# Recurrent block of a two-layer decoder: roots, exponentials, scans and output pairs in another order

## The chip, the cores and the metric

The kernel runs on one core of a Trainium2 chip. The metric is the device time of one execution in microseconds, given as the median of several runs.

## The reference, cut to what matters

Layer 0 is attention and a dense SwiGLU. Layer 1, where the change acts, is the recurrent block below and an expert SwiGLU (2 of 8 experts for each of 256 tokens). All is float32.

```python
def rglru_block(h, w_in, conv_w, conv_b, ga_w, ga_b, gx_w, gx_b, lam_param, w_out):
    gate_br, x_br = jnp.split(h @ w_in, 2, axis=-1)          # 1024 -> 1280 + 1280
    gate_br = jax.nn.gelu(gate_br)
    xc = conv_b + sum(xp[:, j:j + S] * conv_w[j] for j in range(CONV_WIDTH))
    r = jax.nn.sigmoid(block_diagonal(xc, ga_w) + ga_b)
    i = jax.nn.sigmoid(block_diagonal(xc, gx_w) + gx_b)
    log_a = -LRU_C * r * jax.nn.softplus(-lam_param)
    a = jnp.exp(log_a)
    mult = jnp.sqrt(-jnp.expm1(2.0 * log_a))
    b = mult * (i * xc)
    _, hs = lax.associative_scan(_lin_combine, (a, b), axis=1)   # h[t] = a[t] h[t-1] + b[t]
    return (hs * gate_br) @ w_out
```

## The kernel before

Weights come in pieces of 1 MB. ScalarE copies each piece rounded to a high part (`hi_upto`), VectorE subtracts to get the low part (`lo_upto`), and TensorE makes three matmuls for each product (high x high, low x high, high x low). In the recurrent block the 1280 channels are 10 blocks of 128 channels x 256 tokens; pieces P_IN to P_IN+4 give the branch of the recurrence, P_IN+5 to P_IN+9 the gate branch (two channel blocks each), and P_OUT to P_OUT+4 the output projection (two channel blocks each, all accumulating in four PSUM banks). The square root of 1 - a^2 is made as (1 + a) times the square root of a negated tanh. Each engine runs its own list in order, and semaphores tie them: an output piece needs its low part (`lo_ready`) and the low part of its pair of y blocks (`yl_ok`), and the last gate piece reuses the PSUM bank of the first (`gelu_ok`). A piece can be rounded only once the matmuls have left the piece that held its slot before; the buffers have four slots. After the output projection come residual, norm and routing, and then the experts, whose weight loads begin once `y_ok` frees the space of the recurrence.

Of the kernel before, what the change touches and what calls it, by code (L numbers as in the profile page):

```python
# [8 lines left out]
F32 = mybir.dt.float32  # L9
# [3 lines left out]
ALU = mybir.AluOpType  # L13
ACT = mybir.ActivationFunctionType
# [14 lines left out]
def build_trunk(nc, x, norm_mix, norm_ffn, norm_final, rel_bias, w_qkv, w_o, lq1, lk1, lq2, lk2, subln,  # L29
# [12 lines left out]
    RB = R // P  # L42
# [51 lines left out]
    P_IN = len(static)  # L94
    static += [cols8(w_in[0], R + 256 * j) for j in range(RB // 2)]
    static += [cols8(w_in[0], 256 * j) for j in range(RB // 2)]
    P_OUT = len(static)
# [64 lines left out]
    with ExitStack() as ctx:  # L162
# [36 lines left out]
        decay2 = small[:, 360:360 + RB]  # L199
# [50 lines left out]
        ix = work[:, 2560:5120].rearrange("p (n t) -> p n t", n=RB)  # L250
        ra = work[:, 5120:7680].rearrange("p (n t) -> p n t", n=RB)
        gate = work[:, 0:2560].rearrange("p (n t) -> p n t", n=RB)
# [60 lines left out]
        a_ok = sem("a_ok")  # L313
# [20 lines left out]
        @block.sync  # L334
        def _(sp):
            for b in range(NB):
                sp.dma_start(xres[:, b, :], x[0, b * P:(b + 1) * P, :]).then_inc(in_x[b], 16)
            sp.dma_start(gain[:, :], norm_mix[0:1, :].to_broadcast([P, D])).then_inc(in_gain, 16)

            def load(n, src, uses=0):  # L340

                if n >= WR:
                    sp.wait_ge(lo_ready, uses * PASS + (n - land_back(n) + 1))
                dst = land(n)[:, 0:src.shape[1] * src.shape[2]]
                sp.dma_start(dst.rearrange("p (c n) -> p c n", c=src.shape[1]), src).then_inc(landed[land_slot(n)], 16)

            for n in range(WR):
                load(n, static[n])
            for n in range(WR, P_MOE):
                if n == P_IN - 3:  # L350
                    sp.wait_ge(on_ready, 2)
                    sp.dma_start(gain[:, :], norm_ffn[1:2, :].to_broadcast([P, D])).then_inc(in_gain, 16)
                    sp.dma_start(wga, ga_w[0].rearrange("n d e -> d n e")).then_inc(in_lru, 16)
                    sp.dma_start(wgx, gx_w[0].rearrange("n d e -> d n e")).then_inc(in_lru, 16)
                load(n, static[n])

            sp.wait_ge(y_ok, 2)
            with nc.sync.Fori(0, E) as p:
                for j, src in enumerate(expert_pieces(p)):
                    load(P_MOE + j, src, uses=p)  # L360
            sp.wait_ge(hn_ready, 5)
            sp.dma_start(gain[:, :], norm_final.rearrange("(a n) -> a n", a=1).to_broadcast([P, D])).then_inc(in_gain, 16)
            sp.wait_ge(route_ok, 1)
            total = nc.sync.value_load(passes.bitcast(I32), min_val=E, max_val=E + XP)
            with nc.sync.If(total > E):
                with nc.sync.Fori(E, total) as p:
                    e = nc.sync.value_load(small[0:1, bass.ds(p + (312 - E), 1)].bitcast(I32), min_val=0,
                                           max_val=E - 1)
                    for j, src in enumerate(expert_pieces(e)):
                        load(P_MOE + j, src, uses=p)  # L370
            sp.wait_ge(rows_in_x, total * 16 + (INIT - 16))
            sp.dma_start(xres[:, :, :], x_rows[0:S, :].rearrange("(b p) n -> p b n", p=P)).then_inc(x_back, 16)
            for b in range(NB):
                sp.wait_ge(hn_ready, 6 + b)
                sp.dma_start(out[0, b * P:(b + 1) * P, :], hn[:, b, :]).then_inc(out_done, 16)
            sp.wait_ge(out_done, 16 * NB)
# [77 lines left out]
        def _(act):  # L454
# [6 lines left out]
            def hi_upto(n):  # L461

                while done[0] <= n:
                    k = done[0]
                    act.wait_ge(landed[land_slot(k)], 16 * landings(k))
                    if k >= half_back(k):
                        act.wait_ge(piece_used, k - half_back(k) + 1)
                    copy(w_hi[:, half_slot(k), :], land(k)).then_inc(hi_ready, 1)
                    done[0] += 1
# [163 lines left out]
            def recurrence_gates(j):  # L633
                act.wait_ge(ri_ps, j + 1)
                if j:
                    act.wait_ge(ix_ok, j)
                else:
                    act.wait_ge(decay_in, 2)
                for m in range(2):
                    b = 2 * j + m  # L640
                    nc.scalar.activation(ig[:, m, :], ps[:, 3, 256 * m:256 * m + 256], ACT.Sigmoid,
                                         bias=gxb[:, b:b + 1]).then_inc(ri_ok, 1)
                    nc.scalar.activation(ra[:, b, :], ps[:, 2, 256 * m:256 * m + 256], ACT.Sigmoid,
                                         bias=gab[:, b:b + 1]).then_inc(act_link, 1)
                    links[0] += 1
                act.wait_ge(act_link, links[0])
                for m in range(2):
                    b = 2 * j + m
                    nc.scalar.activation(rt[:, b, :], ra[:, b, :], ACT.Tanh,
                                         scale=decay[:, b:b + 1]).then_inc(t_ok, 1)  # L650
# [9 lines left out]
                hi_upto(P_IN + j + 3)  # L660
            hi_upto(P_IN + RB // 2 + 3)
            recurrence_gates(RB // 2 - 1)
            act.wait_ge(t_ok, RB)
            for b in range(RB):
                nc.scalar.activation(ra[:, b, :], ra[:, b, :], ACT.Exp, scale=decay2[:, b:b + 1]).then_inc(a_ok, 1)  # L665
            for g in range(2):
                n0, n1 = g * RB // 2, (g + 1) * RB // 2
                nc.scalar.activation(hs[:, n0:n1, :], rt[:, n0:n1, :], ACT.Sqrt, scale=-1.0).then_inc(sqt_ok, 1)
            act.wait_ge(sqt_ok, 2)
            for j in range(RB // 2):  # L670
                act.wait_ge(piece_used, P_IN + RB // 2 + j + 1)
                nc.scalar.activation(gate[:, 2 * j:2 * j + 2, :], ps[:, GATE_BANKS[j], :].rearrange("p (n t) -> p n t", n=2),
                                     ACT.Gelu_apprx_tanh).then_inc(gelu_ok, 1)
                hi_upto(P_IN + RB // 2 + j + 3)
            for j in range(RB // 2):
                act.wait_ge(y_ok, j + 1)
                copy(yT_hi[:, 2 * j:2 * j + 2, :], gate[:, 2 * j:2 * j + 2, :]).then_inc(yh_ok, 1)
                hi_upto(P_OUT + j + 2)


            hi_upto(P_MOE)
# [94 lines left out]
        def _(dve):  # L776
# [4 lines left out]
            def link(ins):  # L781
                links[0] += 1
                ins.then_inc(dve_link, 1)
                dve.wait_ge(dve_link, links[0])

            def lo_upto(n):

                while done[0] <= n:
                    k = done[0]
                    dve.wait_ge(hi_ready, k + 1)  # L790
                    V.tensor_tensor(w_lo[:, half_slot(k), :], land(k), w_hi[:, half_slot(k), :].bitcast(F32),  # L791
                                    ALU.subtract).then_inc(lo_ready, 1)
                    done[0] += 1
# [269 lines left out]
            lo_upto(P_IN + RB // 2 + 2)  # L1063
            dve.wait_ge(xc_ok, RB // 2)
            times(RB // 2 - 1)
            lo_upto(P_IN + RB // 2 + 3)
            dve.wait_ge(a_ok, RB)

            for g in range(2):
                n0, n1 = g * RB // 2, (g + 1) * RB // 2  # L1070
                dve.wait_ge(sqt_ok, g + 1)
                link(V.scalar_tensor_tensor(hs[:, n0:n1, :], ra[:, n0:n1, :], 1.0, hs[:, n0:n1, :], ALU.add, ALU.mult))
                link(V.tensor_tensor(ix[:, n0:n1, :], ix[:, n0:n1, :], hs[:, n0:n1, :], ALU.mult))
                for n in range(n0, n1):
                    V.tensor_tensor_scan(hs[:, n, :], ra[:, n, :], ix[:, n, :], 0.0, ALU.mult,  # L1075
                                         ALU.add).then_inc(dve_link, 1)
                    links[0] += 1
                lo_upto(P_IN + RB // 2 + 4 + g)
            dve.wait_ge(dve_link, links[0])
            for j in range(RB // 2):  # L1080
                pair = gate[:, 2 * j:2 * j + 2, :]
                dve.wait_ge(gelu_ok, j + 1)
                V.tensor_tensor(pair, pair, hs[:, 2 * j:2 * j + 2, :], ALU.mult).then_inc(y_ok, 1)
                dve.wait_ge(yh_ok, j + 1)
                V.tensor_tensor(yT_lo[:, 2 * j:2 * j + 2, :], pair, yT_hi[:, 2 * j:2 * j + 2, :].bitcast(F32),  # L1085
                                ALU.subtract).then_inc(yl_ok, 1)
                lo_upto(P_OUT + j + 2)
            lo_upto(P_MOE)
            dve.wait_ge(sum_ps, 5)
            add_to_x(2, 0, 0)  # L1090
# [710 lines left out]
```

## Time and profile before

| | before |
|---|---|
| median time of 3 runs | 1444.8 us (1444.45 to 1444.95) |
| profiled execution: own time, span | 1436.59 us, 1434.4 us |
| granted TensorE clock, mean | 0.989 |
| busy TensorE matmul | 1384.4 us (97%) |
| busy VectorE | 1135.2 us (79%) |
| busy ScalarE | 936.4 us (65%) |
| HBM traffic over the span | 305 GB/s |

The profile is of one execution, and its times count from the start of its span. A line of the chain of waits is start, duration and what held the end at that time. A line of the timeline is start, duration, engine, line, operation, and in brackets the idle time before it and what ended that. The stretches view gives for each stretch its length, the busy time of each engine with the number of instructions, the granted TensorE clock (1.00 is 2.4 GHz), the share of DMA time and GB/s. The recurrent block runs from about 344 to 449 us.

### The profile page before, as it was taken

The numbers are of one execution on the slowest core, as the hardware profiler recorded it, in microseconds if no ns is written. First come the engines' busy times: TensorE is split into PE (matmuls) and PEld (weight loads), VectorE is DVE, ScalarE is ACT, GpSimd is POOL, SyncE is SP. The second block draws the span as 40 slices with busy tenths as digits, with TensorE's granted clock in tenths as the row PEclk, the third lists the DMA queues.
The fourth block names the chain that finished last, engine by engine and source line by source line (L and its number), as shares of the span: only waits on it lengthen the run. The fifth ranks groups of instructions, "written<-read, shape, count | busy, mean of one in ns | idle before, by whom it ended". The sixth has DMA issues, their size and how long they took to land.

```text
span 1434.4 us, 18304 instructions
## 1 busy us (share of the span) xinstructions
PE 1384.4 (97%) x6787; PEld 1163.0 (81%) x6787; DVE 1135.2 (79%) x1017; ACT 936.4 (65%) x736; POOL 47.0 (3%) x54
## 2 busy tenths in 40 slices
PE   6997999999989999999999999999999999999996
PEld 5885888888978887888888888888888888888885
DVE  5677544455777899988989889898898988989886
ACT  4554543444765777776777777777677777777774
POOL 3000000000000000000000000000000000000000
PEclk9998999999999999999999999999999999999998
DMA  9424555573437899999999999999999999999991
GB/s 301 162 89 132 183 183 176 192 242 116 147 134 307 317 394 357 384 393 375 360 393 408 337 396 391 353 380 390 374 355 395 408 335 399 393 357 369 400 373 75
DMA packets 147274, 438.42 MB, mean 306 GB/s; under 512 B 7240, under 2 KB 30400, under 8 KB 147232
## 3 DMA queue, kind: packets, MB, share of 16 engines
q1 hardware_dynamic: 143392, 425.49, 78.9%
q0 software_dynamic: 3840, 12.36, 3.0%
q8 instruction: 28, 0.46, 0.1%
q14 instruction: 14, 0.11, 0.0%
HBM read 429.94 MB, written 7.88 MB: 305 GB/s over the span
## 4 chain that ended last, share of the span: by engine, by line
PE 89%; DVE 6%; ACT 2%; DMA 1%; issue 1%; DVEq 0%; SPq 0%; POOL 0%; ACTq 0%; POOLq 0%
PE ps L1316 84%; PE ps L1713 2%; DVE w_lo L1201 1%; DVE w_lo L791 1%; DMA w_ring<-in_attn_w_qkv_dram 1%; DMA work<-rel_scratch 1%; PE ps L1758 0%; PE ps L1584 0%; ACT w_hi L459 0%; DVE work L1075 0%; DVE xt_lo L835 0%; PE ps L1530 0%; PE ps L1645 0%; ACT work L665 0%; DVE hn L821 0%
## 5 line engine op out<-in xcount | busy, mean ns | idle before, releaser
L459 ACT ACTIVATE w_hi<-w_ring 128x2048 fp32r<-128x2048 f32 x256 | 487.4, 1916 | 200.3 <-PE ps L1316 188.7
L1201 DVE TENSOR_TENSOR w_lo<-w_ring,w_hi 128x2048 fp32r<-128x2048 f32 x191 | 433.8, 2287 | 69.1 <-ACT w_hi L459 68.9
L1316 PE MATMUL ps<-w_hi,xt_hi 128*128 128x512 f32 (+1 forms) x1152 | 451.6, 392 | 5.7 <-DVE xt_lo L835 4.6
L1316 PE MATMUL ps<-w_lo,xt_hi 128*128 128x512 f32 (+1 forms) x1152 | 446.6, 388 | 0.0
L1316 PE MATMUL ps<-w_hi,xt_lo 128*128 128x512 f32 (+1 forms) x1152 | 446.3, 387 | 0.0
L1316 PE MATMUL ps<-w_hi,split 128*128 128x512 f32 x1152 | 358.1, 392 | 7.4 <-DVE split L1085 4.1
L459 ACT ACTIVATE w_hi<-work 128x2048 fp32r<-128x2048 f32 x144 | 275.4, 1918 | 114.2 <-PE ps L1316 114.2
L1201 DVE TENSOR_TENSOR w_lo<-work,w_hi 128x2048 fp32r<-128x2048 f32 x141 | 320.8, 2287 | 35.1 <-ACT w_hi L459 34.4
L1316 PEld LDWEIGHTS ps<-w_hi,split 128*128 128x128 f32 x1152 | 215.5, 188 | 55.5 <-issue 7.9
L1316 PEld LDWEIGHTS ps<-w_hi,xt_hi 128*128 128x128 f32 x1152 | 217.4, 189 | 49.9 <-DVE xt_lo L835 5.0
L1316 PEld LDWEIGHTS ps<-w_lo,xt_hi 128*128 128x128 f32 x1152 | 217.1, 188 | 44.8
L1316 PEld LDWEIGHTS ps<-w_hi,xt_lo 128*128 128x128 f32 x1152 | 217.5, 189 | 42.9 <-issue 0.2
L1316 PE MATMUL ps<-w_lo,split 128*128 128x512 f32 x576 | 224.8, 390 | 0.0
L791 DVE TENSOR_TENSOR w_lo<-w_ring,w_hi 128x2048 fp32r<-128x2048 f32 x65 | 147.8, 2287 | 58.3 <-ACT w_hi L459 58.1
L1316 PEld LDWEIGHTS ps<-w_lo,split 128*128 128x128 f32 x576 | 108.5, 188 | 22.8
L1316 PE MATMUL ps<-xt_hi,w_hi 128*128 128x256 f32 x288 | 83.9, 291 | 6.6 <-DVE xt_lo L835 3.4
L1316 PE MATMUL ps<-xt_lo,w_hi 128*128 128x256 f32 x288 | 81.9, 285 | 0.0
L1316 PE MATMUL ps<-xt_hi,w_lo 128*128 128x256 f32 x288 | 81.9, 285 | 0.0
L459 ACT ACTIVATE split<-ps 128x1024 fp32r<-128x1024 f32 (+2 forms) x45 | 36.1, 813 | 68.4 <-PE ps L1530 50.0
L1316 PEld LDWEIGHTS ps<-xt_hi,w_hi 128*128 128x128 f32 x288 | 55.8, 194 | 7.7 <-DVE xt_lo L835 3.5
L1316 PEld LDWEIGHTS ps<-xt_lo,w_hi 128*128 128x128 f32 x288 | 55.8, 194 | 0.1
L1316 PEld LDWEIGHTS ps<-xt_hi,w_lo 128*128 128x128 f32 x288 | 55.7, 193 | 0.0
(264 smaller groups left out, 691.3 us busy)
## 6 DMA issues: line engine op xcount, KB each, us to landing
w_ring<-in_moe_w_up_dram SPq DMA_DIRECT2D x72, 1024.0 KB, 8.6
w_ring<-in_moe_w_down_dram SPq DMA_DIRECT2D x72, 1024.0 KB, 6.4
work<-in_moe_w_gate_dram SPq DMA_DIRECT2D x64, 1024.0 KB, 7.7
w_ring<-in_moe_w_gate_dram SPq DMA_DIRECT2D x48, 1024.0 KB, 7.2
work<-in_moe_w_up_dram SPq DMA_DIRECT2D x40, 1024.0 KB, 8.4
work<-in_moe_w_down_dram SPq DMA_DIRECT2D x40, 1024.0 KB, 6.2
w_ring<-in_attn_w_qkv_dram SPq DMA_DIRECT2D x12, 1024.0 KB, 8.5
w_ring<-in_ffn_w_gate_dram SPq DMA_DIRECT2D x11, 1024.0 KB, 5.1
```

Of the source, the lines that this page charges most:

```text
L459: return nc.scalar.activation(out, in_, ACT.Copy)
L791: V.tensor_tensor(w_lo[:, half_slot(k), :], land(k), w_hi[:, half_slot(k), :].bitcast(F32), ALU.subtract).then_inc(lo_ready, 1)
L1201: V.tensor_tensor(w_lo[:, half_slot(n), :], land(n), w_hi[:, half_slot(n), :].bitcast(F32), ALU.subtract).then_inc(lo_ready, 1)
L1316: ins = T.matmul(acc, stationary, moving, start=start and k == 0, stop=stop and k == 2)
L1713: ins = T.transpose(ps[:, TB + m // 4, P * (m % 4):P * (m % 4) + P], act_e[:, P * m:P * m + P], ident[:, :])
```

## The change

ScalarE rounds the last gate piece (P_IN+9) ahead of the roots, then makes the two roots, then the ten exponentials, then the gelus. VectorE first multiplies i*xc with both roots, and then, for each half of the channels, multiplies with 1 + a and scans. The first two output pairs are made between the two halves, the other three behind the second. Roundings and low parts of the output pieces are interleaved in another order. The first expert piece is the last one split ahead of the routing in both engines, where before the second was rounded on ScalarE (and its low part made on VectorE) there too. The expert loads wait for three pairs in place of two.

```diff
--- before.py
+++ after.py
@@ -354,7 +354,7 @@
                     sp.dma_start(wgx, gx_w[0].rearrange("n d e -> d n e")).then_inc(in_lru, 16)
                 load(n, static[n])
 
-            sp.wait_ge(y_ok, 2)
+            sp.wait_ge(y_ok, 3)
             with nc.sync.Fori(0, E) as p:
                 for j, src in enumerate(expert_pieces(p)):
                     load(P_MOE + j, src, uses=p)
@@ -660,22 +660,39 @@
                 hi_upto(P_IN + j + 3)
             hi_upto(P_IN + RB // 2 + 3)
             recurrence_gates(RB // 2 - 1)
+            hi_upto(P_IN + RB - 1)
             act.wait_ge(t_ok, RB)
-            for b in range(RB):
-                nc.scalar.activation(ra[:, b, :], ra[:, b, :], ACT.Exp, scale=decay2[:, b:b + 1]).then_inc(a_ok, 1)
             for g in range(2):
                 n0, n1 = g * RB // 2, (g + 1) * RB // 2
                 nc.scalar.activation(hs[:, n0:n1, :], rt[:, n0:n1, :], ACT.Sqrt, scale=-1.0).then_inc(sqt_ok, 1)
+            for b in range(RB):
+                nc.scalar.activation(ra[:, b, :], ra[:, b, :], ACT.Exp, scale=decay2[:, b:b + 1]).then_inc(a_ok, 1)
             act.wait_ge(sqt_ok, 2)
-            for j in range(RB // 2):
+
+            def gelu(j):
                 act.wait_ge(piece_used, P_IN + RB // 2 + j + 1)
                 nc.scalar.activation(gate[:, 2 * j:2 * j + 2, :], ps[:, GATE_BANKS[j], :].rearrange("p (n t) -> p n t", n=2),
                                      ACT.Gelu_apprx_tanh).then_inc(gelu_ok, 1)
-                hi_upto(P_IN + RB // 2 + j + 3)
-            for j in range(RB // 2):
+
+            def y_high(j):
                 act.wait_ge(y_ok, j + 1)
                 copy(yT_hi[:, 2 * j:2 * j + 2, :], gate[:, 2 * j:2 * j + 2, :]).then_inc(yh_ok, 1)
-                hi_upto(P_OUT + j + 2)
+
+            gelu(0)
+            gelu(1)
+            hi_upto(P_OUT)
+            y_high(0)
+            y_high(1)
+            gelu(2)
+            hi_upto(P_OUT + 1)
+            gelu(3)
+            hi_upto(P_OUT + 2)
+            gelu(4)
+            y_high(2)
+            hi_upto(P_OUT + 3)
+            y_high(3)
+            y_high(4)
+            hi_upto(P_OUT + 4)
 
 
             hi_upto(P_MOE)
@@ -1063,28 +1080,48 @@
             lo_upto(P_IN + RB // 2 + 2)
             dve.wait_ge(xc_ok, RB // 2)
             times(RB // 2 - 1)
-            lo_upto(P_IN + RB // 2 + 3)
-            dve.wait_ge(a_ok, RB)
-
-            for g in range(2):
+            lo_upto(P_IN + RB - 1)
+
+            def steps(g):
                 n0, n1 = g * RB // 2, (g + 1) * RB // 2
-                dve.wait_ge(sqt_ok, g + 1)
-                link(V.scalar_tensor_tensor(hs[:, n0:n1, :], ra[:, n0:n1, :], 1.0, hs[:, n0:n1, :], ALU.add, ALU.mult))
-                link(V.tensor_tensor(ix[:, n0:n1, :], ix[:, n0:n1, :], hs[:, n0:n1, :], ALU.mult))
+                dve.wait_ge(a_ok, n1)
+                link(V.scalar_tensor_tensor(ix[:, n0:n1, :], ra[:, n0:n1, :], 1.0, ix[:, n0:n1, :], ALU.add, ALU.mult))
                 for n in range(n0, n1):
                     V.tensor_tensor_scan(hs[:, n, :], ra[:, n, :], ix[:, n, :], 0.0, ALU.mult,
                                          ALU.add).then_inc(dve_link, 1)
                     links[0] += 1
-                lo_upto(P_IN + RB // 2 + 4 + g)
-            dve.wait_ge(dve_link, links[0])
-            for j in range(RB // 2):
+                dve.wait_ge(dve_link, links[0])
+
+            def y_product(j):
                 pair = gate[:, 2 * j:2 * j + 2, :]
                 dve.wait_ge(gelu_ok, j + 1)
                 V.tensor_tensor(pair, pair, hs[:, 2 * j:2 * j + 2, :], ALU.mult).then_inc(y_ok, 1)
+
+            def y_low(j):
                 dve.wait_ge(yh_ok, j + 1)
-                V.tensor_tensor(yT_lo[:, 2 * j:2 * j + 2, :], pair, yT_hi[:, 2 * j:2 * j + 2, :].bitcast(F32),
-                                ALU.subtract).then_inc(yl_ok, 1)
-                lo_upto(P_OUT + j + 2)
+                V.tensor_tensor(yT_lo[:, 2 * j:2 * j + 2, :], gate[:, 2 * j:2 * j + 2, :],
+                                yT_hi[:, 2 * j:2 * j + 2, :].bitcast(F32), ALU.subtract).then_inc(yl_ok, 1)
+
+            for g in range(2):
+                n0, n1 = g * RB // 2, (g + 1) * RB // 2
+                dve.wait_ge(sqt_ok, g + 1)
+                link(V.tensor_tensor(ix[:, n0:n1, :], ix[:, n0:n1, :], hs[:, n0:n1, :], ALU.mult))
+            steps(0)
+            y_product(0)
+            y_product(1)
+            lo_upto(P_OUT)
+            y_low(0)
+            y_low(1)
+            steps(1)
+            lo_upto(P_OUT + 1)
+            y_product(2)
+            lo_upto(P_OUT + 2)
+            y_product(3)
+            y_low(2)
+            y_product(4)
+            lo_upto(P_OUT + 3)
+            y_low(3)
+            y_low(4)
             lo_upto(P_MOE)
             dve.wait_ge(sum_ps, 5)
             add_to_x(2, 0, 0)
```

## Rows read from the trace of the kernel before

**Rows 1.** Chain of waits, 395 to 450 us: start us, us, what

```profile
...
418.80 27.68 PE ps L1316 x114
...
```

**Rows 2.** Timeline of ScalarE, VectorE and TensorE, 398 to 419 us

```profile
...
398.90 2.44 ACT L668 ACTIVATE work<-work 128x1280 f32<-128x1280 f32 x2
...
403.62 1.92 ACT L459 ACTIVATE w_hi<-w_ring 128x2048 fp32r<-128x2048 f32 x1
...
406.28 2.27 DVE L791 TENSOR_TENSOR w_lo<-w_ring,w_hi 128x2048 fp32r<-128x2048 f32 x1
...
408.69 0.35 PE L1316 MATMUL ps<-xt_hi,w_hi 128*128 128x256 f32 x1 [1.94 <-DVE w_lo L791]
...
418.80 1.19 PE L1316 MATMUL ps<-w_hi,split 128*128 128x512 f32 x2 [4.12 <-DVE split L1085]
...
```

**Rows 3.** Stretches of 3 us: busy time by engine, granted clock, DMA share

```profile
...
418.00:421.00 3.00, 2.20 (x5) 1.82 (x6) 3.00 (x3) 0.00 (x0) 0.00 (x0) 0.62 0.83 329
...
427.00:430.00 3.00, 3.00 (x15) 2.46 (x15) 2.30 (x3) 0.86 (x2) 0.00 (x0) 1.00 1.05 401
...
```

## The prediction

> Around the change TensorE is the bound with two holes: it waits 1.94 us for the low part of the last gate piece and 4.12 us for the first output pair, which comes only after both halves of the scans [rows 2]. Behind the second hole the granted clock is 0.62 before it returns to 1.00 [rows 3]. The output matmuls then run without a gap for 27.68 us; at 0.225 us each at the full clock the 114 of them would take 25.65 us, so the fall costs about 2.0 us [rows 1].
>
> The change rounds the last gate piece at about 395 us, when its slot comes free, in place of 403.62 [rows 2], but roots and exponentials follow it, so the first gelu ends near 408.2 instead of 403.2. The last gate piece now waits for that gelu (its PSUM bank): TensorE resumes near 408.2, a gain of only 0.5 us, and ends the piece at 414.0. VectorE ends the first scans near 408.9 and has the first output pair at 413.5, so the 4.12 us hole closes. A new hole opens: the low part of the second output piece stands behind the second scans and is ready near 421.0, while TensorE finishes the first piece at 419.4; 1.6 us lost. The later pieces are ready in time. The 90 remaining matmuls then end at about 441.3 instead of 446.5: 5.2 us gained, with holes no longer than the 1.94 us that left the clock up.
>
> Given back: the second expert piece is no longer split ahead of the routing, which puts 1.92 us of ScalarE and 2.27 us of VectorE [rows 2] into that stretch; I expect some 0.7 us of it on TensorE, at the fifth expert piece. The experts keep the rest: TensorE bounds them.
>
> The strongest way to the other side: the two new holes lengthen and each lowers the clock, and the moved split falls wholly on the routing chain, which would end near 1447.5 us.
>
> I predict 1440.3 us, in a range of 1438.3 to 1442.7; faster by over 0.2% with a chance of 0.79, within 0.2% 0.15, slower 0.06.

## The result and the profile after

| | before | changed |
|---|---|---|
| median of 20 runs each | 1442.01 us (1437.1 to 1446.37) | 1438.9 us (1431.88 to 1441.32) |
| ratio, 95% interval | | 0.997, 0.9957 to 0.9983 |
| profiled execution: own time, span | 1436.59, 1434.4 us | 1434.34, 1432.1 us |
| granted TensorE clock, mean | 0.989 | 0.990 |

The kernel is faster by 0.3%, between 0.17% and 0.43%; the two medians alone differ by 3.1 us, or 0.22%. Both profiled executions were faster than the medians of their kernels, by 5.4 and 4.6 us, so the profiles show where the time of one execution went and not the level of the kernel. The difference of the two spans, 2.3 us, isn't the gain: in the profiled execution of the changed kernel the recurrent block began 2.83 us later, for reasons ahead of the change (the last group of gate sigmoids on ScalarE started at 392.50 us, before at 389.67). Times below are therefore counted from the start of that group in each trace.

| from the last group of gate sigmoids, us | before | changed |
|---|---|---|
| last gate piece starts on TensorE | 19.02 | 18.72 |
| output matmuls end | 56.81 | 52.11 |
| first expert matmul | 74.14 | 69.63 |
| end of the span | 1044.73 | 1039.60 |

Timeline of TensorE in the changed kernel, the two rows with a wait in the recurrent block, which answer to the waits of 1.94 and 4.12 us in [rows 2]:

```profile
411.22 0.38 PE L1353 MATMUL ps<-xt_hi,w_hi 128*128 128x256 f32 x1 [1.63 <-ACT work L674]
423.92 0.70 PE L1353 MATMUL ps<-w_hi,split 128*128 128x512 f32 x2 [1.22 <-DVE w_lo L808]
```

The last gate piece now waits for the first gelu (L674 is the gelu), not for its own low part. The wait ahead of the first output pair is gone: TensorE goes from the last gate piece straight to the first output piece. The second row is new, a wait for the low part of the second output piece.

Chain of waits of the changed kernel from the second gate piece to the output matmuls (start, us, what), which answers to [rows 1]:

```profile
392.32 5.77 PE ps L1353 x48
...
398.16 1.92 ACT w_hi L459
...
400.10 1.28 ACT L667
...
401.39 2.44 ACT work L667 x2
...
405.96 3.30 ACT work L669 x8
...
410.57 1.08 ACT work L674 x2
411.65 1.81 ACT w_hi L459
...
413.49 2.29 DVE w_lo L808
415.78 1.20 DVE split L1102 x2
416.99 1.41 DVE work L1088
...
419.03 2.42 DVE work L1090 x4
...
421.48 2.30 DVE w_lo L808
...
423.92 20.69 PE ps L1353 x90
```

Read backwards it says why TensorE stood at 423.92: the low part made at 421.48 is behind the second half of the scans (L1090), that behind two low parts of pairs (L1102), and the whole chain behind the rounding at 398.16, which ScalarE could begin only when TensorE had left the second gate piece at 398.09 (for this piece the slot of the rounded copy is the one of three pieces before, not of four).

Stretches of the changed kernel (length, busy TensorE, weight loads, VectorE, ScalarE, GpSimd, then granted clock, DMA share, GB/s), which answer to [rows 3]:

```profile
412.00:415.00 3.00, 3.00 (x27) 3.00 (x26) 2.75 (x3) 3.00 (x5) 0.00 (x0) 1.00 0.00 0
...
418.00:421.00 3.00, 3.00 (x15) 2.49 (x14) 2.96 (x6) 1.56 (x2) 0.00 (x0) 1.00 0.71 291
421.00:424.00 3.00, 1.78 (x9) 1.19 (x8) 2.97 (x3) 0.00 (x0) 0.00 (x0) 1.00 0.00 0
```

The clock stays at 1.00 through both waits, where before it was 0.62 behind the long one.

### The profile page after: what moved, and what is told of

It is laid out like the page before. It is cut to its first block, busy times and chain, and to the rows that moved or that the text cites. A ratio compares the mean times of both kernels' runs of the same rounds, so it can differ in the third digit from the quotient of the medians.

```text
span 1432.1 us, 18306 instructions
## 1 busy us (share of the span) xinstructions
PE 1383.4 (97%) x6787; PEld 1162.6 (81%) x6787; DVE 1134.8 (79%) x1017; ACT 936.2 (65%) x736; POOL 48.0 (3%) x54
## 4 chain that ended last, share of the span: by engine, by line
PE 89%; DVE 5%; ACT 2%; DMA 2%; issue 1%; SPq 0%; DVEq 0%; POOL 0%; ACTq 0%; POOLq 0%
PE ps L1353 84%; PE ps L1750 2%; DVE w_lo L1238 1%; DMA w_ring<-in_attn_w_qkv_dram 1%; DVE w_lo L808 1%; ACT w_hi L459 1%; PE ps L1621 1%; PE ps L1795 0%; DMA work<-rel_scratch 0%; PE ps L1567 0%; PE ps L1652 0%; PE ps L1682 0%; PE ps L1494 0%; PE ps L1442 0%; ACT work L669 0%
```

## The experiments

Theory A: the gain is the first output pairs being made between the halves of the scans, so that TensorE has them when the gate pieces end. Theory B: the gain is the early rounding of the last gate piece and the roots ahead of the exponentials.

### The pairs behind both halves again

```diff
             steps(0)
+            steps(1)
             y_product(0)
...
             y_low(1)
-            steps(1)
             lo_upto(P_OUT + 1)
```

> The changed kernel with one thing undone: the second half of the scans runs straight behind the first, and the first two output pairs are made behind both. The early rounding, the roots ahead of the exponentials and the products in two passes stay. Theory A (the gain is the first output pair no longer standing behind the second scans): that half takes 1.48 + 3.02 us on VectorE in the trace of the changed kernel, so the first output matmul comes some 4 us later, the wait before it is about 4 us again with the granted clock falling behind it, and the wait for the second output piece goes; from the start of the last group of gate sigmoids to the end of the output matmuls about 56 us (56.8 before, 52.1 after the change), the time within 1 us of the kernel before. Theory B (the gain is the last gate piece rounded early and the roots ahead of the exponentials): that stretch stays at 52 to 53 us and the time near the changed kernel's.

Measured: 1441.79 us against 1442.17 us of the kernel before on the same chip, ratio 0.9999 (0.9981 to 1.0017). Counted from the last gate sigmoids (at 389.37 us) the output matmuls end at 55.93 us. The wait ahead of the first output pair, in the timeline of TensorE:

```profile
417.60 1.15 PE L1353 MATMUL ps<-w_hi,split 128*128 128x512 f32 x2 [3.49 <-DVE split L1102]
```

The stretch behind it and the chain of waits of the same kernel:

```profile
418.00:421.00 3.00, 3.00 (x8) 2.32 (x8) 3.00 (x4) 2.48 (x4) 0.00 (x0) 0.50 0.88 325
```

```profile
417.60 27.70 PE ps L1353 x114
```

The wait is back with 3.49 us, the clock falls to 0.50 behind it, and the 114 output matmuls take 27.70 us as they did in [rows 1]. This one move takes the gain away, with the early rounding and the new order of roots and exponentials in place. Theory B falls as the carrier of the gain.

### The last gate piece rounded late, with a second low part delayed

```diff
-            hi_upto(P_IN + RB - 1)
             act.wait_ge(t_ok, RB)
...
             times(RB // 2 - 1)
-            lo_upto(P_IN + RB - 1)
```

> The changed kernel with one thing undone: the last gate piece is rounded on ScalarE behind the first two gelus, as before the change, and its low part made on VectorE behind the first two pair products; the pairs stay between the halves of the scans. Theory A (pairs between the scans carry the gain, and the early rounding only makes ScalarE wait 3.17 us for a slot ahead of the roots and puts 1.92 us more there): roots, exponentials and gelus come about 5 us earlier, the last gate piece starts 0.5 us earlier, VectorE has the second output piece ready before the first is used up, and no wait is left among the output matmuls; from the last group of gate sigmoids to their end about 49.5 to 50.5 us against 52.1 in the changed kernel; the time 1.5 to 2.5 us below the changed kernel's. Theory B (the early rounding carries the gain): the wait ahead of the last gate piece grows and that stretch goes back to 55 us or more, the time towards the kernel before.

Measured: 1440.02 us, ratio 0.9996 (0.9979 to 1.0013); the output matmuls end 57.53 us from the last gate sigmoids. The edit did more than it was meant to. The line taken out of VectorE's list made two low parts, also that of the gate piece before the last, and TensorE stood 6.68 us ahead of that piece. It doesn't decide between the theories.

### The last gate piece alone rounded late

```diff
-            hi_upto(P_IN + RB - 1)
             act.wait_ge(t_ok, RB)
...
             times(RB // 2 - 1)
-            lo_upto(P_IN + RB - 1)
+            lo_upto(P_IN + RB - 2)
```

> The edit that the earlier run of late rounding was meant to be. That one delayed two low parts on VectorE, the last gate piece's and also that of the gate piece before it, and TensorE stood 6.68 us ahead of that earlier piece; so it didn't answer. Here the low part of the last gate piece alone comes behind the first two pair products, and its rounding behind the first two gelus; all else is as changed. From the start of the last group of gate sigmoids: rounding of the last gate piece done at about 15.9 us, its low part at 18.1, the piece runs from 18.2 to 24.0, and the second output piece is ready at about 28.3, before the first is used up. Theory A (pairs between the scans carry the gain): output matmuls end at about 49.9 us against 52.1 in the changed kernel, with no wait among them. Theory B (the early rounding carries it): 55 us or more.

Measured: 1434.31 us against 1443.75 us of the kernel before on the same chip, ratio 0.9922 (0.99 to 0.9945). Timeline of TensorE and chain of waits:

```profile
409.14 0.36 PE L1352 MATMUL ps<-xt_hi,w_hi 128*128 128x256 f32 x1 [1.25 <-DVE w_lo L807]
```

```profile
409.14 31.86 PE ps L1352 x162
```

The last gate piece (48 matmuls) and all 114 output matmuls run as one block, without a wait, and end 50.19 us from the last gate sigmoids (390.81 us), 1.92 us ahead of the changed kernel and 6.62 us ahead of the kernel before. ScalarE in this kernel and in the changed one (timelines):

```profile
393.32 1.28 ACT L666 ACT_TABLE_LOAD   x1
394.62 2.44 ACT L666 ACTIVATE work<-work 128x1280 f32<-128x1280 f32 x2
...
403.78 1.09 ACT L673 ACTIVATE work<-ps 128x512 f32<-128x512 f32 x2
```

```profile
398.16 1.92 ACT L459 ACTIVATE w_hi<-w_ring 128x2048 fp32r<-128x2048 f32 x1 [3.17 <-PE ps L1353]
400.10 1.28 ACT L667 ACT_TABLE_LOAD   x1
...
410.57 1.08 ACT L674 ACTIVATE work<-ps 128x512 f32<-128x512 f32 x2
```

From the last gate sigmoids the first gelu starts at 12.97 us here and at 18.07 us in the changed kernel: the early rounding costs 3.17 us of waiting for a slot and 1.92 us of rounding ahead of everything that the recurrence needs. It is a loss, not a part of the gain. The interval of this kernel's ratio lies wholly below that of the changed kernel (0.9957 to 0.9983).

### The pairs between the halves, alone

The kernel before, with exponentials first, products in front of each half and the late rounding, and of the change only this order on VectorE (and what it needs of ScalarE's order, the start of the expert loads, and the moved split of the second expert piece). The low part of the last gate piece comes behind the first two pair products here, where in the kernel before it came straight behind the first scans:

```diff
+            steps(0)
+            y_product(0)
+            y_product(1)
+            lo_upto(P_OUT)
+            y_low(0)
+            y_low(1)
+            steps(1)
+            lo_upto(P_OUT + 1)
...
```

> The kernel before with one part of the change alone: the first two output pairs between the halves of the scans, with the order of the later roundings and low parts and the later start of the expert loads that go with it. Exponentials stay ahead of the roots, both products stay in front of each half's scans, and the last gate piece is rounded behind the first two gelus. Theory A (this part carries the gain): last gate piece from about 20.3 us, output matmuls from 26.1, second output piece ready at 32.0 behind the second half of products and scans, the end at about 52.7 us, or up to 54.7 if the clock falls in the wait of some 3 us ahead of the last gate piece; 56.8 before, 52.1 in the changed kernel. Theory B (the other parts carry it): 56 us or more, the time that of the kernel before.

Measured: 1440.04 us against 1443.75 us, ratio 0.997 (0.9956 to 0.9984), the same as the whole change. The output matmuls end 53.65 us from the last gate sigmoids (391.13 us). Timeline of TensorE, the stretches behind it, and the chain of waits:

```profile
411.49 0.55 PE L1350 MATMUL ps<-xt_hi,w_hi 128*128 128x256 f32 x1 [3.28 <-DVE w_lo L807]
```

```profile
411.00:414.00 3.00, 2.51 (x12) 2.54 (x13) 3.00 (x3) 3.00 (x3) 0.00 (x0) 0.55 0.48 123
414.00:417.00 3.00, 3.00 (x24) 3.00 (x24) 2.96 (x4) 0.40 (x1) 0.00 (x0) 0.88 1.03 422
```

```profile
411.49 33.28 PE ps L1350 x162
```

Behind the wait of 3.28 us ahead of the last gate piece the clock is lower, and the block of 162 matmuls takes 1.42 us more than the 31.86 us above; the output pairs are in time for all of it.

The kernel with the last gate piece alone rounded late differs from this one by the roots ahead of the exponentials and the products made with both roots ahead of the scans. It ends the output matmuls at 50.19 us where this one ends them at 53.65 us, and took 1434.31 us against 1440.04 us on the same chip; the intervals of their ratios don't meet. So that new order of roots, exponentials and products, which theory B had joined with the early rounding, gains too: 3.46 us in these traces (1.42 us of them the lower clock), of which the early rounding takes 1.92 us back in the changed kernel.

### The long wait filled

The kernel before, with 16 spare matmuls ahead of the output matmuls:

```diff
             pe.wait_ge(t_ok, RB)
+            keep_warm(2, 16)
             for j in range(RB // 2 - 1):
```

> The kernel before the change, with 16 extra matmuls of 512 columns behind the last gate piece, into a bank that the output matmuls overwrite; nothing else moves. If the slow first output piece of the kernel before comes from the clock falling in the 4.12 us of idle TensorE, the granted clock stays at 1.00 behind it and the stretch of the 114 output matmuls that took 27.68 us takes 25.6 to 26.0 us. If it comes from something else behind that wait (late operands, memory), it stays near 27.7 us.

Measured: 1444.1 us in a single execution, which the spread of the kernel before covers; the trace is what counts. Timeline of TensorE: the last gate piece, the spare matmuls, and the starts of the first and the second output piece; then the stretches of the last gate piece and of the first output piece:

```profile
410.59 0.36 PE L1316 MATMUL ps<-xt_hi,w_hi 128*128 128x256 f32 x1 [1.94 <-DVE w_lo L791]
...
417.89 3.82 PE L1405 MATMUL ps<-xt_hi 128*128 128x512 f32 x16
421.79 0.73 PE L1316 MATMUL ps<-w_hi,split 128*128 128x512 f32 x2
...
428.19 0.74 PE L1316 MATMUL ps<-w_hi,split 128*128 128x512 f32 x2 [0.67 <-DVE split L1085]
```

```profile
411.00:414.00 3.00, 3.00 (x19) 3.00 (x18) 2.93 (x3) 1.02 (x1) 0.00 (x0) 0.63 0.81 250
414.00:417.00 3.00, 3.00 (x23) 3.00 (x22) 3.00 (x6) 0.00 (x0) 0.00 (x0) 0.80 0.25 102
...
421.00:424.00 3.00, 2.92 (x14) 2.08 (x13) 2.95 (x3) 0.01 (x1) 0.00 (x0) 1.00 0.63 259
424.00:427.00 3.00, 3.00 (x15) 2.49 (x14) 2.74 (x2) 0.22 (x1) 0.00 (x0) 1.00 0.02 5
```

The output matmuls begin at the full clock, so the slow first piece of the kernel before was the clock. The expected 25.6 to 26.0 us was missed: the block took 27.2 us, from 421.79 to 448.96, as TensorE met a wait of 0.67 us for the second pair, and the 90 matmuls behind it took 20.77 us, 0.23 us each. And in this execution the clock fell behind the earlier wait of 1.94 us, which in the trace of the kernel before it had not:

```profile
409.00:412.00 3.00, 3.00 (x28) 3.00 (x27) 2.93 (x3) 1.11 (x1) 0.00 (x0) 1.00 0.72 236
```

The last gate piece took 7.49 us for it instead of 5.99 us (408.69 to 414.68).

### The second expert piece split early again

```diff
-            hi_upto(P_MOE)
+            hi_upto(P_MOE + 1)
...
-            lo_upto(P_MOE)
+            lo_upto(P_MOE + 1)
```

> The changed kernel with the second expert piece split ahead of the routing again, as before the change. If leaving it for the routing costs TensorE time, the stretch from the end of the output matmuls to the first expert matmul, 17.5 us in the changed kernel (17.3 before), shrinks, and the wait of 0.7 us for a low part in the first expert pass goes or moves, the first 42 expert pieces ending up to 0.7 us sooner. If it costs nothing, both stay as they are within 0.2 us.

Measured: 1435.06 us in a single execution. From the end of the output matmuls (445.22 us) to the first expert matmul (462.54 us) 17.32 us, against 17.52 us in the changed kernel and 17.33 us before. TensorE's only wait for a low part between 480 and 1400 us is 0.7 us in all three. In these traces the split that moved into the routing costs at most 0.2 us; each is a single execution, and the clock fell at another moment of the routing in each, so a smaller price can't be told from that.

## Why the prediction came near the gain and missed the level it was counted from

**The main cause** is the order of output pairs and scans. Before, both halves of the scans ran ahead of the first output pair, so TensorE stood 4.12 us, and the granted clock was 0.62 in the stretch of 3 us around the end of that wait. With the first two pairs made between the halves, that wait is gone. This part alone gave a ratio of 0.997 (0.9956 to 0.9984) to the kernel before, the same as the whole change (0.9957 to 0.9983); with this part alone undone the ratio was 0.9999 (0.9981 to 1.0017). In the traces, counted from the start of the last group of gate sigmoids, the output matmuls end at 56.81 us before, at 53.65 us with this part alone, at 52.11 us with the whole change and at 55.93 us with this part alone undone.

**The step that failed** is the level that the forecast time was counted from, the first term of its sum. It was put at 1444.8 us, the median of three runs that differed by 0.5 us; over 20 runs the kernel before has a median of 1442.0 us and spreads from 1437.1 to 1446.4 us, so the term was 2.8 us too high. The forecast 1440.3 us, 4.5 us or 0.31% below its own base, is a gain of only 1.7 us or 0.12% from the measured one; 1438.9 us and 0.30% were measured. Three runs that agree closely did not give the level of the kernel.

**The long wait closes and the clock stays up**: so it came. From the last gate sigmoids the output matmuls end 4.70 us earlier (52.11 against 56.81 us); 5.2 us were forecast. The share of the clock was put at about 2.0 us, with 0.225 us for a matmul at the full clock. In the changed kernel the last 90 output matmuls took 0.23 us each, which makes the share about 1.5 us (an estimate: 27.68 us less 114 times 0.23 us). That it was the clock is shown: with the wait filled by spare matmuls the granted clock behind it was 1.00 instead of 0.62. That waits of up to 1.94 us leave the clock up held in the changed kernel, but not always: in the execution with spare matmuls the same 1.94 us was followed by a granted clock of 0.63.

**A gain of only 0.5 us at the last gate piece**, as it now waits for the first gelu: 0.30 us were measured (18.72 against 19.02 us). The prediction saw that the early rounding delays the gelus, but did not price the rounding by itself. It is a loss: with the last gate piece rounded behind the first two gelus instead, the rest of the change as it is, the output matmuls end another 1.92 us earlier and the kernel's ratio to the one before is 0.9922 (0.99 to 0.9945). ScalarE's list is in order, so a rounding that must wait 3.17 us for a slot holds up roots, exponentials and gelus behind it. The roots ahead of the exponentials, with both products ahead of the scans, are a second gain: with the pairs between the halves and the last gate piece rounded late, they moved the end of the output matmuls from 53.65 to 50.19 us and the time from 1440.04 to 1434.31 us on the same chip. The early rounding takes more than half of that back in the trace.

**A new wait of 1.6 us for the second output piece**: 1.22 us. **The 90 remaining matmuls** took 20.69 us, where 20.25 us follow from 0.225 us each.

**0.7 us given back in the first experts**, by the split of the second expert piece moved into the routing: mis-sized. The stretch from the output matmuls to the first expert matmul grew by 0.19 us, and with that split put back ahead of the routing it was 17.32 us instead of 17.52 us. In these traces nothing was given back among the experts: from the first expert matmul to the end of the span the changed kernel took 969.97 us, the kernel before 970.59 us. The first expert matmul came 4.51 us earlier in all; that this meets the forecast 4.5 us is luck, two misses that cancel, 0.5 us too much at the output matmuls and 0.5 us too much given back.

**The other side**, the new waits growing and lowering the clock, did not come about in the changed kernel (both waits stayed under 1.94 us, clock 1.00).

**Open**: the kernel with the whole change but the last gate piece rounded late gained 7.9 to 14.4 us by its interval, while its trace shows 6.6 us less in this block. Behind the block the clock was low for longer in that execution (the gather behind the routing took 6.87 us against 3.86 us), and its first expert matmul came only 3.55 us earlier than in the trace of the kernel before, which at 1436.59 us is itself faster than each of the 20 runs of that kernel. The wait of 1.94 us ahead of the last gate piece, which the old order has, cost 1.5 us of clock in one execution and nothing in another; with it the difference would be 8.1 us, an estimate from one trace. Whether it does so in the runs behind the median wasn't tried, and single traces don't settle the size of these gains.

## What to carry to other kernels

When a loop over halves feeds an engine that works in order, make the first half's results all the way to what the waiting engine needs before starting the second half, and look for what that engine meets next: here the second weight piece stood behind the second half. Put nothing that may have to wait for another engine at the front of an in-order list; a rounding made "early" there delayed all behind it. Undo the parts of a change one at a time: here two of them gained and one lost. Take the level of a kernel from more than three runs before an absolute time is forecast, and compare two traces from a common event just ahead of the change, not from the start of the span.

## What the runs showed of the hardware that was not expected

Waits of nearly equal length do not always have the same effect on the clock. The same wait of 1.94 us left it at 1.00 in one execution and was followed by stretches of 0.63 and 0.80 in another (the kernel before, without and with spare matmuls behind it); waits of 1.63, 1.25 and 1.22 us left it at 1.00, waits of 3.28, 3.49, 4.12 and 6.68 us were followed by 0.50 to 0.62. The Trainium skill, TensorE: Matmul & The Clock Gate, Part 1, says of a kernel's start that the number of matmuls at the low clock varies from run to run of the same kernel. These two executions, whose code is equal up to there, differ in such a way far from the start, with the last gate piece at 5.99 us in one and 7.49 us in the other.

Far behind the change the clock came back at different moments, too. The gather behind the routing, 32 matmuls, ran at the full clock in the changed kernel and at half of it in the changed kernel with the first two pairs put back behind both halves (chains of waits, then a stretch of the second):

```profile
458.12 1.08 PE ps L1682 x8
...
459.23 2.90 PE ps L1682 x24
```

```profile
458.81 6.86 PE ps L1682 x32
```

```profile
461.00:464.00 3.00, 3.00 (x16) 3.00 (x16) 1.70 (x2) 1.99 (x2) 0.00 (x0) 0.50 0.00 0
```

That is some 2.9 us, against 3.1 us between the medians of the kernels before and after, in a stretch whose code is the same in both. The changed kernel with its last gate piece rounded late had the slow gather too (6.87 us), the kernel before had not (3.86 us); from one trace of each it can't be said whether the kernel or the execution decides. The spread of one kernel goes with the clock: of 20 runs of the changed kernel the one at a mean granted clock of 0.992 took 1432.89 us and the one at 0.982 took 1441.32 us.

A change of ScalarE's function table took 1.31 us in the changed kernel: the roots end at 403.83 us, the load of 1.28 us runs from 403.85 us, and the exponentials start at 405.14 us, 0.01 us behind its end. The Trainium skill, ScalarE: Activation LUTs, What ACT_TABLE_LOAD costs, adds a drain of about 1.38 us to every switch to another set; the trace of the changed kernel shows none beside the load, and the measurement decides here.
